# Key transposes of a gated linear attention start at the landing of the values' weights; the fifth key goes into the gated output's buffer

## The chip, the cores and the metric

The kernel runs on the 8 cores of one Trainium2 chip. Every core does the same program on one sequence of the batch of 8, with no traffic between cores. The metric is the device time of the slowest core, in microseconds. A core has a matmul engine (TensorE, PE in the profile), a vector engine (VectorE, DVE), a scalar engine (ScalarE, ACT), GpSimd (POOL) and SyncE (SP), which here only issues transfers. All of them wait for each other on semaphores.

## The reference, cut to what matters

```
def _gla_mixer(x, w_in, w_gate_up, b_gate, gn, w_out):      # per sequence: 2048 tokens, D = 1024
    q, k, v, r, gl = split(x @ w_in)                         # 512 | 512 | 1024 | 1024 | 16 columns
    log_a = log_sigmoid(gl @ w_gate_up + b_gate) / 16
    cum   = cumsum(log_a) within chunks of 64 tokens;  tot = its last row
    k_dec = k * exp(tot - cum)                               # each key decayed to its chunk's end
    upd   = k_dec^T v  for each chunk and head               # 4 heads, dk 128, dv 256
    state = exp(tot) * state + upd                           # chunk after chunk
    o     = q @ state                                        # read with the state after the chunk
    o     = rmsnorm_per_head(o) * gn * silu(r)
    return o @ w_out

x = x + _gla_mixer(rmsnorm(x), ...);   x = x + conv_ffn(rmsnorm(x))      # layer 0
x = x + short_conv_mixer(rmsnorm(x));  x = x + conv_ffn(rmsnorm(x))      # layer 1, then a final rmsnorm
```

`v` are the values, `r` is the out-gate (`silu(r)` multiplies the output). Both have 1024 columns of `w_in` of their own.

## The kernel before, in words

A core keeps its 2048 tokens as 16 tiles of 128. The attention comes first and ends at about 290 us of the span; the two feed-forward layers and the short convolution follow, and the change doesn't touch them.

Tokens are also taken in four segments of 512 (four tiles). For a segment `s` the queries and keys of each head `h` are computed transposed, with the features on the partitions and the tokens along the row, since the decays are cumulative along the tokens. A key of a segment and head has a number, `m = 4 * s + h`. DVE multiplies it with its decays (`key`, L1676) and writes 128 x 512 values in bf16 into the buffer `KEYS[m]`. For the update of the state it must stand with the tokens on the partitions, so SP issues a transposing transfer from `KEYS[m]` into the tensor `QK`, which lies in `X` (`turn_k`, L449; rows `X<-gl_s`, `X<-gl_ot`, `X<-ffn_ga`, `X<-gl_of` of the profile, by the buffer that the key lies in). The first 12 keys (segments 0 to 2) are made ahead of the tile loop, the last 4 within it.

The list `KEYS` (L282 to L286) has no memory of its own: it lends buffers whose real use comes later. The state `gl_s` lends four places, the transposed outputs `gl_ot` four, the scratch area `ffn_ga` three (`KDT`), and the gated output `gl_of` (`OF`) one. `kturned(m)` (L414) names the semaphore that tells when key `m` has been transposed. For the first 12 keys there is one semaphore for each segment, and it is waited on at the full count of its four keys.

The tile loop, for each tile `i`, does: the values (`value`, L856 with `hh` as weights), the out-gate (`gate_out`, L856 with `wring` as weights), the update of the state (`update`, L887, which uses the transposed keys), the state itself on DVE (`state`, L1693 and L1697), its cast on ACT (`cast`, L1300), the reading of the state by the queries (`read`, L903), the squares for the norm on ACT (L1308), their power on POOL (L539, L542), and the gated output on DVE (`gated`, L1707), which writes `gl_of`. SP transposes `gl_of` into `gl_ot` (`turn_of`, L468), and PE multiplies it with `w_out` (`out`, L911).

What sets the order around the change: every engine has a program of its own, written out by hand, and works it off strictly in order. SP issues four tiles of `x`, then waits on a weights' semaphore (L474), then issues the 12 transposes, then goes on with the tile loop. The weights' transfers are issued by POOL (queue q0): the queries' and keys' columns, tiles of `x`, the values' columns (`hh<-a_w_in`, L620, semaphore `d_wv`), the out-gate's (`wring<-a_w_in`, L622, semaphore `d_wr`), and then the rows of `w_out` (L592, semaphores `d_wo`), which DVE scales into place (`weight_out`, L1682). SP's transfers run in queue q1.

A buffer that was lent has to be free before its real use. In PE's `update`, `gl_s` is free when the segment's keys are transposed. `gated(0)` on DVE is the first to write `gl_of`, so it waits (L1703). `turn_of(0)` and `turn_of(1)` on SP are the first to write `gl_ot`, so they wait too (L466).

Of the kernel before, what the change touches and what calls it, by code (L numbers as in the profile page):

```python
# [156 lines left out]
def own(i):  # L157

    return (0, 1) if i % 2 == 0 else (2, 3)
# [21 lines left out]
class Prog:  # L181
# [29 lines left out]
    def buffers(self):  # L211
# [71 lines left out]
        for buf in (self.S[:].rearrange("p h v -> p (h v)").bitcast(BF16), ot[:, 0, :], ot[:, 1, :]):  # L283
            for c in range(buf.shape[1] // 512):
                self.KEYS.append(buf[:, c * 512:(c + 1) * 512])
        self.KEYS += self.KDT + [self.OF[:, 0:512]] + self.KDT + [self.KDT[0]]  # L286

    def semaphores(self):
        s = self.nc.alloc_semaphore
# [142 lines left out]
    def sp_program(self):  # L432
        sp = Eng(self.nc.sync)
        dma = self.nc.sync.dma_start
        turn = self.nc.sync.dma_start_transpose
        X, QK = self.X, self.QK

        def gamma(n, g, before):
            sp.wait_ge(self.v_sc, before)
            dma(out=self.GB[g][:], in_=self.gam_d[n:n + 1, :].to_broadcast([128, D])).then_inc(self.d_gam[g], 16)  # L440

        def ask_x(i):
            dma(out=self.home(i), in_=self.xv[i]).then_inc(self.d_x[i], 16)

        def turn_k(s, h):
            m = 4 * s + h
            sp.wait_ge(self.v_k, m + 1)
            sem, _ = self.kturned(m)
            turn(out=QK[:, s * 4:s * 4 + 4, 512 + h * 128:512 + (h + 1) * 128], in_=self.KEYS[m]).then_inc(sem, 16)  # L449

        def load_x(i):
            sp.wait_ge(self.p_o, 2 * (i - 8) + 2)
            dma(out=X[:, i, :], in_=self.xv[i]).then_inc(self.d_x2[i - 8], 16)

        def turn_xn(n):
            i = n % 16
            sp.wait_ge(self.v_sc, n + 1)
            sem, _ = self.turned(n)
            turn(out=self.XN[:, :, i * 128:(i + 1) * 128], in_=self.XTM[n % 3]).then_inc(sem, 16)

        def turn_of(i):
            sp.wait_ge(self.v_of, 4 * i + 4)
            if i >= 2:
                sp.wait_ge(self.p_add, 2 * (i - 2) + 2)
            else:
                sp.wait_ge(*self.kturned(7))  # L466
            sem, _ = self.oturned(i)
            turn(out=self.OT[i % 2], in_=self.OF[:]).then_inc(sem, 16)  # L468

        for i in range(4):  # L470
            ask_x(i)
        dma(out=self.vecs[:], in_=self.vecs_d[:, 0:NV0]).then_inc(self.d_vec, 16)

        sp.wait_ge(self.d_wr, 64)  # L474
        for s in range(3):
            for h in range(4):
                turn_k(s, h)
        for i in range(NTT - 1):
            if i >= 2 and i % 2 == 0:
                load_x(7 + i // 2)  # L480
            turn_of(i)
            if i == 0:

                sp.wait_ge(*self.oturned(0))
                for n in range(12, 14):
                    sp.wait_ge(self.v_wo, n - 6)
                    ask_x(n)
                gamma(1, 1, 0)
            for w, h in EXTRA.get(i, []):
                if w == "k":  # L490
                    turn_k(3, h)
            if i == 2:
                for n in (12, 13):
                    sp.wait_ge(self.v_sc, n + 1)
                    ask_x(n + 2)
            for n in NORMS.get(i, []):
                turn_xn(n)
        load_x(15)
        turn_of(15)
        for i in range(13, 16):  # L500
            turn_xn(NF0 + i)
        sp.wait_ge(self.v_scan, 8)
        sp.wait_ge(self.p_gl, 4)
        dma(out=self.taps, in_=self.vecs_d[:, NV0:NV]).then_inc(self.d_taps, 16)
        gamma(2, 0, NF0)
        for i in range(NTT):
            turn_xn(NB + i)
        gamma(3, 1, NB)
        for i in range(NTT):
            turn_xn(NF1 + i)  # L510
        gamma(4, 0, NF1)
        for i in range(NTT):
            sp.wait_ge(self.v_sc, NFIN + i + 1)
            dma(out=self.ov[i], in_=X[:, i, :]).then_inc(self.d_out, 16)
# [1120 lines left out]
    def dve_gla(self):  # L1635
        dve = self.dve
# [63 lines left out]
        def gated(i):  # L1700
            g = i % 2
            dve.wait_ge(self.g_rso, i + 1)
            dve.wait_ge(*(self.oturned(i - 1) if i else self.kturned(11)))  # L1703
            for h in range(HEADS):
                dve.wait_ge(self.a_r, 2 * i + h // 2 + 1)
                hs = slice(h * 256, (h + 1) * 256)
                vector.scalar_tensor_tensor(self.OF[:, hs], PS[:, own(i)[h // 2], (h % 2) * 256:(h % 2 + 1) * 256],  # L1707
                                            self.RSO[g][:, h:h + 1], self.SR[g][:, hs], ALU.mult, ALU.mult).then_inc(
                    self.v_of, 1)
# [75 lines left out]
        for i in range(NTT - 1):  # L1785
            if i - 2 in GATES:
                scan(3, GATES[i - 2])
            gated(i)
            if i == 0:
                for kc in range(4, 8):  # L1790
                    weight_out(kc)
                dve.wait_ge(self.v_wo, 8)
                unmask()
            else:
                state(i + 1, 0)
                state(i + 1, 1)
            for w, h in EXTRA.get(i, []):
                if w == "q":
                    query(3, h, extra_bank("q", h))
                elif w == "k":  # L1800
                    key(3, h, extra_bank("k", h))
            if i >= 1:
                for n in range(2):
                    self.dve_add(PH_GLA, i - 1, n, own(i)[n])
            for n in NORMS.get(i, []):
                self.dve_scale(n, PH_GLA)
        gated(15)
        self.dve_unit(0, 0, 6)
        self.dve_scale(NF0 + 13, PH_GLA)
# [244 lines left out]
```

## Time and profile before

| | us |
|---|---|
| median of 3 runs | 1376.19 (1375.19 to 1377.46) |
| the profiled execution's own time | 1374.89 |
| span of its slowest core (core 3) | 1373.4 |
| spans of the 8 cores | 1369.3 to 1373.4 |
| PE busy | 1344.8 (98% of the span) |
| DVE busy | 1030.0 (75%) |
| ACT busy | 644.6 (47%) |
| POOL busy | 207.9 (15%) |

The span is from a core's first to its last instruction; the profiled execution's own time is 1.5 us longer than it. PE is busy nearly all the time, at its full granted clock but for a few stretches, so the time that can move lies in PE's few idle stretches and in the stretches at half clock. Since the slowest core counts, a wait that only some cores have is worth what it adds to the slowest of them.

### The profile page before, as it was taken

The page shows a single profiled execution, that of the slowest core. Times are in us where ns is not written, and L with a number is a line of the kernel's source. Part 1 is how long each engine was busy: PE and PEld are TensorE (multiplying, and loading weights), DVE is VectorE, ACT ScalarE, POOL GpSimd, SP SyncE. Part 2 cuts the span into 40 slices and gives each one's busy share as a digit, 9 for nine tenths or more (in the row PEclk, how much of TensorE's full clock was granted, in tenths as well). Part 3 has the DMA queues.
Part 4 walks back from the last instruction along what each step waited for, and adds up shares of the span by engine and source line. Part 5 has one row for each costly group of instructions (what it writes and reads, how often), then busy time and mean ns, then how long its engine had stood idle before and what let it go on. Part 6 is the DMA issues. An engine that isn't in the chain of part 4 may idle for free.

```text
span 1373.4 us, 20336 instructions; the slowest of 8 cores (1369.3 to 1373.4 us)
## 1 busy us (share of the span) xinstructions
PE 1344.8 (98%) x6418; PEld 604.9 (44%) x6418; DVE 1030.0 (75%) x1381; ACT 644.6 (47%) x1139; POOL 207.9 (15%) x319
## 2 busy tenths in 40 slices
PE   7999999999999999999999999999999999999997
PEld 3434444444444444444444444444444444444443
DVE  5766666667898788977795555676789888897778
ACT  5756775644530555035563333345452055503556
POOL 6222121201201121012000001000111012101200
PEclk9999999999999999999999999999999999999999
DMA  9986423925651764445555334256175166434525
GB/s 200 207 168 125 84 55 69 132 54 86 89 82 16 101 78 67 63 61 66 85 113 77 47 47 62 35 109 104 18 97 79 19 97 78 69 55 62 76 58 219
DMA packets 139641, 116.98 MB, mean 85 GB/s; under 512 B 85009, under 2 KB 118033, under 8 KB 139538
## 3 DMA queue, kind: packets, MB, share of 16 engines
q0 software_dynamic: 53552, 76.79, 37.9%
q1 hardware_dynamic: 85984, 38.90, 13.2%
q8 instruction: 54, 0.88, 0.3%
q14 instruction: 49, 0.40, 0.1%
q10 hardware_dynamic: 2, 0.00, 0.0%
HBM read 155.74 MB, written 8.39 MB: 120 GB/s over the span
## 4 chain that ended last, share of the span: by engine, by line
PE 75%; DVE 8%; DMA 5%; issue 5%; ACT 4%; SPq 2%; POOL 1%; DVEq 0%; ACTq 0%; POOLq 0%
PE PS L1002 18%; PE PS L1019 15%; PE PS L1133 13%; PE PS L1154 12%; PE PS L1081 5%; PE PS L856 4%; PE PS L1167 4%; PE PS L911 3%; DVE ffn_ga L1865 3%; DMA wring<-a_w_in 3%; DVE ffn_ga L1869 2%; SPq L449 1%; PE PS L773 1%; ACT ffn_ga L1429 1%; DMA gl_ot<-gl_of 1%
## 5 line engine op out<-in xcount | busy, mean ns | idle before, releaser
L1002 PE MATMUL PS<-xn,wring 128*128 128x512 bf16 x1664 | 362.7, 379 | 0.0
L1002 PEld LDWEIGHTS PS<-xn,wring 128*128 128x128 bf16 x1664 | 162.8, 98 | 196.3 <-issue 0.2
L1154 PE MATMUL PS<-xn,wring 128*128 128x512 bf16 x768 | 165.9, 379 | 0.0
L1429 ACT ACTIVATE ffn_ga<-ffn_ga 128x1024 f32<-128x1024 f32 x88 | 93.0, 1057 | 151.6 <-DVE ffn_ga L1869 151.5
L1444 ACT ACTIVATE ffn_ga<-PS 128x512 f32<-128x512 f32 x72 | 42.8, 595 | 226.0 <-PE PS L1019 226.0
L1584 DVE TENSOR_TENSOR X<-X,PS 128x512 f32<-128x512 f32 x224 | 139.5, 682 | 6.6 <-PE PS L1133 6.3
L1019 PE MATMUL PS<-xn,wring 128*128 128x512 bf16 x576 | 130.2, 379 | 0.0
L1154 PEld LDWEIGHTS PS<-xn,wring 128*128 128x128 bf16 x768 | 75.1, 98 | 90.6
L1133 PE MATMUL PS<-wring,hh 128*128 128x512 bf16 x512 | 113.1, 379 | 1.8 <-DVE hh L1909 1.8
L1528 DVE TENSOR_TENSOR X<-X,PS 128x512 f32<-128x512 f32 x128 | 84.2, 683 | 29.8 <-PE PS L911 16.8
L1909 DVE TENSOR_TENSOR hh<-ffn_ga,PS 128x1024 bf16<-128x1024 f32 x52 | 63.5, 1221 | 49.4 <-ACT ffn_ga L1429 49.2
L1217 ACT ACTIVATE xtm<-X 128x1024 bf16<-128x1024 f32 x68 | 71.9, 1057 | 58.8 <-DVE X L1528 49.6
L1019 PEld LDWEIGHTS PS<-xn,wring 128*128 128x128 bf16 x576 | 56.4, 98 | 68.0
L567 POOL DMA_DIRECT2D wring<-f_w_up x40 | 22.1, 560 | 414.7 <-PE PS L1002 183.8
L1081 PE MATMUL PS<-wring,hh 128*128 128x512 bf16 x384 | 83.2, 379 | 0.0
L1133 PEld LDWEIGHTS PS<-wring,hh 128*128 128x128 bf16 x512 | 49.8, 98 | 63.1 <-issue 3.7
L580 POOL DMA_DIRECT2D wring<-f_w_up x36 | 43.5, 1443 | 215.8 <-DMA wring<-f_w_up 215.8
L1632 DVE SCALAR_TENSOR_TENSOR xtm<-X,rst,gamma 128x1024 bf16<-128x1024 f32 x48 | 61.4, 1280 | 10.5 <-ACT rst L1227 7.0
L1865 DVE SCALAR_TENSOR_TENSOR ffn_ga<-ffn_ga,vecs_sb 128x1024 f32<-128x1024 f32 x44 | 56.4, 1281 | 13.8 <-ACT ffn_ga L1421 13.0
L1865 DVE SCALAR_TENSOR_TENSOR ffn_ga<-ffn_ga,gl_misc 128x1024 f32<-128x1024 f32 x44 | 56.4, 1281 | 13.6 <-ACT ffn_ga L1421 12.4
L856 PE MATMUL PS<-wring,xn 128*128 128x512 bf16 x256 | 60.5, 380 | 1.7 <-ACT gl_v L1284 1.7
L1697 DVE SCALAR_TENSOR_TENSOR gl_s<-gl_s,gl_dec,PS 128x256 f32<-128x256 f32 x124 | 52.7, 476 | 12.1 <-ACT gl_sb L1300 5.1
(162 smaller groups left out, 1919.5 us busy)
## 6 DMA issues: line engine op xcount, KB each, us to landing
wring<-f_w_up POOLq DMA_DIRECT2D x80, 256.0 KB, 8.5
wring<-f_w_up POOLq DMA_DIRECT2D x40, 512.0 KB, 9.5
wring<-f_w_down POOLq DMA_DIRECT2D x44, 256.0 KB, 9.5
X<-x SPq DMA_DIRECT2D x16, 512.0 KB, 4.5
out<-X SPq DMA_DIRECT2D x16, 512.0 KB, 2.6
wring<-b_w_in POOLq DMA_DIRECT2D x12, 512.0 KB, 9.8
X<-x POOLq DMA_DIRECT2D x8, 512.0 KB, 15.9
wring<-a_w_in POOLq DMA_DIRECT2D x8, 256.0 KB, 14.7
```

Of the source, the lines that this page charges most:

```text
L856: ins = mm(PS[:, b, :], XN[:, kc, i * 128:(i + 1) * 128], w(kc), start=(kc == 0), stop=(kc == KC - 1))
L1002: ins = mm(self.PS[:, b0 + t, :], w[:, gu, 2 * jb + kc // 4, kc % 4 * 128:(kc % 4 + 1) * 128], self.XN[:, kc, c:c + 512], start=(kc == 0), ...
L1019: ins = mm(PS[:, bank, :], w[:, gu, slot, k * 128:(k + 1) * 128], right(k), start=(start and k == 0), stop=(k == 3), skip_group_check=(not ...
L1081: ins = mm(self.PS[:, banks[k % 8], :], self.H[:, c, i * 128:(i + 1) * 128], self.row(("d", layer, t, c))[:, n * 512:(n + 1) * 512], start ...
L1133: ins = mm(self.PS[:, banks[q], :], left, right, start=(n == 0 and r in (0, 1, 3)), stop=(n == 3), skip_group_check=(r in (2, 4, 5, 6)))
L1154: ins = mm(self.PS[:, PBC[q % 8], :], w[:, kc, (j % 2) * 128:(j % 2 + 1) * 128], self.XN[:, kc, tt * 512:(tt + 1) * 512], start=(kc == 0), ...
L1217: scalar.activation(squared, src, AF.Square, scale=1.0 / 32.0, accum_out=ss).then_inc(self.a_ss, 1)
L1429: self.nc.scalar.activation(A[:], A[:], AF.Silu).then_inc(self.a_silu, 1)
L1528: self.nc.vector.tensor_tensor(xs, xs, self.PS[:, b, :], ALU.add).then_inc(self.v_add, 1)
L1584: vector.tensor_tensor(xs, xs, self.PS[:, banks[q], :], ALU.add).then_inc(self.v_add, 1)
L1865: self.nc.vector.scalar_tensor_tensor(A[:], G[:, 1:1025], self.vcol("f_conv%d1" % layer, j), A[:], ALU.mult, ALU.add).then_inc(self.v_t1, 1)
L1909: vector.tensor_tensor(self.H[:, hj, hh * 1024:(hh + 1) * 1024], A[:], self.PS[:, bu:bu + 2, :], ALU.mult).then_inc(self.v_h, 1)
```

## The change

Three things, in three places. The order of the buffers in `KEYS` becomes: keys 0 to 3 in `gl_s` as before, key 4 in `gl_of`, keys 5 to 8 in `gl_ot`, keys 9 to 11 in `ffn_ga`; keys 12 to 15 stay where they were. SP's wait ahead of the 12 transposes is on the values' weights and no longer on the out-gate's. And the two waits that guard the lent buffers follow the new order: `gated(0)` waits for key 4 (by the segment's semaphore, so for keys 4 to 7) and no longer for key 11 (keys 8 to 11); `turn_of(0)` and `turn_of(1)` wait for key 8 (so for keys 8 to 11) and no longer for key 7 (keys 4 to 7).

```
-        self.KEYS += self.KDT + [self.OF[:, 0:512]] + self.KDT + [self.KDT[0]]
+        self.KEYS = self.KEYS[0:4] + [self.OF[:, 0:512]] + self.KEYS[4:8] + self.KDT + self.KDT + [self.KDT[0]]
...
             if i >= 2:
                 sp.wait_ge(self.p_add, 2 * (i - 2) + 2)
             else:
-                sp.wait_ge(*self.kturned(7))
+                sp.wait_ge(*self.kturned(8))
...
-        sp.wait_ge(self.d_wr, 64)
+        sp.wait_ge(self.d_wv, 64)
         for s in range(3):
             for h in range(4):
                 turn_k(s, h)
...
             dve.wait_ge(self.g_rso, i + 1)
-            dve.wait_ge(*(self.oturned(i - 1) if i else self.kturned(11)))
+            dve.wait_ge(*(self.oturned(i - 1) if i else self.kturned(4)))
```

SP's instructions from its first to the first transposes of the tile loop: the 12 transposes of keys in the middle are named by the buffer that they read (`gl_s`, `gl_ot`, `ffn_ga`, `gl_of`), and `+` and `-` are the program changed and before.

```order
 L472 DMA vecs_sb<-vecs 128x102
 L449 DMA_TRANSPOSE X<-gl_s 128x4x128 x4
+L449 DMA_TRANSPOSE X<-gl_of 128x4x128
 L449 DMA_TRANSPOSE X<-gl_ot 128x4x128 x4
 L449 DMA_TRANSPOSE X<-ffn_ga 128x4x128 x3
-L449 DMA_TRANSPOSE X<-gl_of 128x4x128
 L468 DMA_TRANSPOSE gl_ot<-gl_of 128x8x128
```

The transpose that reads `gl_of` moves from the twelfth place among the keys to the fifth, and seven others move back by one place. There are as many as before.

DVE where it writes keys 3 to 11 before the change (L1676; L1653 are the decays' scans, L1663 queries, L1682 the rows of `w_out`):

```order
30 L1676 TENSOR_TENSOR gl_s<-PS,ffn_ga 128x512
31 L1632 SCALAR_TENSOR_TENSOR xtm<-X,ffn_ga,gamma 128x1024
32 L1653 SCALAR_TENSOR_TENSOR ffn_ga<-gl_mask,ffn_ga 128x1040
33 L1676 TENSOR_TENSOR gl_ot<-PS,ffn_ga 128x512 x2
...
41 L1663 TENSOR_SCALAR X<-PS 128x4x128
42 L1676 TENSOR_TENSOR ffn_ga<-PS,ffn_ga 128x512 x3
43 L1676 TENSOR_TENSOR gl_of<-PS,ffn_ga 128x512
44 L1682 TENSOR_SCALAR hh<-X,vecs_sb 128x1024 x2
```

The same stretch of DVE in the changed kernel:

```order
30 L1676 TENSOR_TENSOR gl_s<-PS,ffn_ga 128x512
31 L1632 SCALAR_TENSOR_TENSOR xtm<-X,ffn_ga,gamma 128x1024
32 L1653 SCALAR_TENSOR_TENSOR ffn_ga<-gl_mask,ffn_ga 128x1040
33 L1676 TENSOR_TENSOR gl_of<-PS,ffn_ga 128x512
34 L1676 TENSOR_TENSOR gl_ot<-PS,ffn_ga 128x512
...
42 L1663 TENSOR_SCALAR X<-PS 128x4x128
43 L1676 TENSOR_TENSOR gl_ot<-PS,ffn_ga 128x512
44 L1676 TENSOR_TENSOR ffn_ga<-PS,ffn_ga 128x512 x3
45 L1682 TENSOR_SCALAR hh<-X,vecs_sb 128x1024 x2
```

Each instruction keeps its place and only its destination is another. PE, ACT and POOL have the same instructions in the same order.

## Rows read from the trace of the kernel before

**Rows 1.** All cores: span from first to last instruction, mean granted clock.
```profile
core 0: 1370.3 us, clock 0.996
...
core 3: 1373.4 us, clock 0.995
...
core 6: 1372.8 us, clock 0.995
```

**Rows 2.** Chain of waits, core 3, first 130 us: start, us, what.
```profile
32.44 34.65 DMA wring<-a_w_in
...
88.53 3.88 DMA X<-gl_of
```

**Rows 3.** Timeline, core 3, DVE: start us, us, engine, line, operation [idle before <-releaser].
```profile
89.94 0.87 DVE L1697 SCALAR_TENSOR_TENSOR gl_s<-gl_s,gl_dec,PS 128x256 f32<-128x256 f32 x2 [0.55 <-ACT gl_sb L1300]
92.57 1.66 DVE L1707 SCALAR_TENSOR_TENSOR gl_of<-PS,ffn_ga,gl_sr 128x256 bf16<-128x256 f32 x4 [1.76 <-DMA X<-gl_of]
```

**Rows 4.** Timeline, core 3, PE.
```profile
77.29 1.89 PE L856 MATMUL PS<-wring,xn 128*128 128x512 bf16 x8
...
84.94 0.63 PE L903 MATMUL PS<-gl_sb,X 128*64 128x256 bf16 x8
...
92.08 0.63 PE L903 MATMUL PS<-gl_sb,X 128*64 128x256 bf16 x8 [2.08 <-ACT gl_sb L1300]
93.60 5.30 PE L856 MATMUL PS<-hh,xn 128*128 128x512 bf16 x16 [0.89 <-DVE gl_of L1707]
```

**Rows 5.** Stretches of 1 us, core 3: busy by engine, then PEclk (granted clock), DMA, GB/s.
```profile
93.00:94.00 1.00, 0.40 (x2) 0.22 (x3) 1.00 (x4) 0.82 (x5) 0.00 (x0) 1.00 0.00 0
...
95.00:96.00 1.00, 1.00 (x4) 0.40 (x3) 1.00 (x2) 0.03 (x1) 0.66 (x2) 0.50 0.61 106
```

**Rows 6.** Timeline, core 0, PE.
```profile
92.13 0.63 PE L903 MATMUL PS<-gl_sb,X 128*64 128x256 bf16 x8 [2.08 <-ACT gl_sb L1300]
92.69 3.63 PE L856 MATMUL PS<-hh,xn 128*128 128x512 bf16 x16
```

**Rows 7.** Timeline, core 6, PE.
```profile
94.34 0.63 PE L903 MATMUL PS<-gl_sb,X 128*64 128x256 bf16 x8 [2.08 <-ACT gl_sb L1300]
95.38 3.61 PE L856 MATMUL PS<-hh,xn 128*128 128x512 bf16 x16 [0.42 <-DVE gl_of L1707]
```

**Rows 8.** Line L620, core 3: issues (ns; first and last start, us) and landing.
```profile
L620 POOL DMA_DIRECT2D hh<-a_w_in x4: 741/745/756, 27.4 to 29.6; - x4
...
DMA to landing us min/median/max: 17.4/21.1/25.5
```

**Rows 9.** Timeline, core 3, DVE, where keys are written.
```profile
62.64 1.29 DVE L1676 TENSOR_TENSOR gl_ot<-PS,ffn_ga 128x512 bf16<-128x512 f32 x2 [0.78 <-ACT ffn_ga L1276]
...
74.11 0.69 DVE L1676 TENSOR_TENSOR gl_of<-PS,ffn_ga 128x512 bf16<-128x512 f32 x1 [0.97 <-PE PS L773]
```

**Rows 10.** Line L449, core 3: the key transposes from issue to landing.
```profile
DMA to landing us min/median/max: 2.4/5.2/13.1
```

**Rows 11.** DMA queues, core 3, 67.2 to 93 us: packets, MB, share of 16 engines.
```profile
q0 software_dynamic: 986, 3.57, 55.7%
q1 hardware_dynamic: 6528, 1.57, 47.5%
```

**Rows 12.** DMA queues, core 3, 66 to 69 us.
```profile
q0 software_dynamic: 262, 0.94, 104.7%
```

**Rows 13.** Timeline, core 3, POOL: the third row of w_out issued.
```profile
64.55 0.53 POOL L592 DMA_DIRECT2D ffn_ga<-a_w_out  x1 [0.19 <-issue]
```

**Rows 14.** DMA issues, core 3, 63 to 66 us: KB each, median us to landing.
```profile
ffn_ga<-a_w_out POOLq DMA_DIRECT2D x1, 512.0 KB, 7.7
```

**Rows 15.** Timeline, core 3, DVE: rows of w_out, then the first state.
```profile
76.04 0.75 DVE L1682 TENSOR_SCALAR hh<-ffn_ga,vecs_sb 128x1024 bf16<-128x1024 f32 x1
79.83 1.42 DVE L1693 COPY gl_s<-PS 128x256 f32<-128x256 f32 x4 [3.05 <-PE PS L887]
```

**Rows 16.** Timeline, core 3, ACT: the last cast ahead of the first reading.
```profile
83.70 0.62 ACT L1300 CAST gl_sb<-gl_s 128x512 bf16<-128x512 f32 x1 [0.17 <-DVE gl_s L1697]
```

More of the change, by code:

```diff
@@ L285, in buffers @@
                 self.KEYS.append(buf[:, c * 512:(c + 1) * 512])
-        self.KEYS += self.KDT + [self.OF[:, 0:512]] + self.KDT + [self.KDT[0]]
+        self.KEYS = self.KEYS[0:4] + [self.OF[:, 0:512]] + self.KEYS[4:8] + self.KDT + self.KDT + [self.KDT[0]]
     def semaphores(self):
@@ L465, in turn_of @@
             else:
-                sp.wait_ge(*self.kturned(7))
+                sp.wait_ge(*self.kturned(8))
             sem, _ = self.oturned(i)
@@ L472, in sp_program @@
         dma(out=self.vecs[:], in_=self.vecs_d[:, 0:NV0]).then_inc(self.d_vec, 16)
-        sp.wait_ge(self.d_wr, 64)
+        sp.wait_ge(self.d_wv, 64)
         for s in range(3):
@@ L1702, in gated @@
             dve.wait_ge(self.g_rso, i + 1)
-            dve.wait_ge(*(self.oturned(i - 1) if i else self.kturned(11)))
+            dve.wait_ge(*(self.oturned(i - 1) if i else self.kturned(4)))
             for h in range(HEADS):
```

## The prediction, made before the changed kernel ran

> **What bounds the kernel now.** I read the cores' spans first, since the slowest counts. Core 3 has 1373.4 us and core 6 1372.8; core 0 stands for those that have about 1370.5 [rows 1]. PE is busy nearly throughout, so I ask what made core 3 about 3 us longer than core 0, and go to its chain of waits in the first 130 us. There the chain leaves PE: it is the transfer of the out-gate's weights, 34.65 us from 32.44 to 67.1, then SP's twelve transpose issues, then the landing of the last, 3.88 us from 88.53 to 92.4 [rows 2]. The timeline of DVE says who waited: the state of tile 1 is done at 90.8, and the gated output of tile 0 starts only at 92.57, after 1.76 us of idle time put down to the transpose of the key in `gl_of` [rows 3]. On PE two idle stretches follow closely: 2.08 us for the cast of the state, up to 92.08, and 0.89 us for the gated output, up to 93.60 [rows 4].
>
> The 2.08 us stand in core 0 as well (92.13), so they belong to the chain of state and casts and not to the transposes. Core 0 has no second wait, and its 16 value matmuls start at 92.69 and take 3.63 us [rows 6]. On core 3 the same 16 take 5.30 us [rows 4]. The stretches say why: at 93 to 94 us the granted clock is 1.00 with PE busy for 0.40 us, and at 95 to 96 us it is 0.50, the lower of the two levels, 1.2 GHz [rows 5]. So the late transpose costs core 3 0.89 + (5.30 - 3.63) = 2.56 us of PE time. Core 6 waits 0.42 us at the same place, with 16 matmuls in 3.61 us, so at full clock [rows 7]. These two are the longest cores.
>
> **The change part by part.** *The earlier start of the transposes.* The values' weights are issued from 27.4 to 29.6 us, the longest taking 25.5 to land, so `d_wv` is complete by 55.1 at the latest [rows 8]; before, SP began at 67.1 [rows 2]. The gain in start is 12.0 us. It can't all be used: keys 6 and 7 are written by 63.9, and key 11 only by 74.8 [rows 9]. The last transpose is thus issued at 74.8 at the earliest instead of 88.5; with 5.2 us to landing in the median it is there at 80.0, and with the longest of before, 13.1 us, at 87.9 [rows 10].
>
> *The exchange of buffers and the wait of the gated output.* It now asks for keys 4 to 7 only. Their last is issued at 63.9 and lands by 69 in the median, by 77.0 with the longest. The gated output is free otherwise at 90.8 [rows 3], so more than 13 us are left and this wait goes on all cores. What is late next is the state of tile 1 ahead of it on DVE itself, which ends at 90.8. Then the gated output runs from about 90.9; its first two heads (half of its 1.66 us) are done by 91.8 [rows 3], and PE, which is in the reading of tile 1 until 92.71 [rows 4], doesn't wait. The stretch then looks like core 0's [rows 6]. As the two idle stretches don't add up any more, I expect full clock too, as on cores 0 and 6. Gain: 2.56 us on core 3, 0.42 on core 6, nothing on core 0 and its like.
>
> *The new wait of `turn_of(0)`* for keys 8 to 11. SP stands there with x tiles, a gamma row and the next transposes queued behind. The gated output ends at about 92.6, and the keys have landed by 87.9 even at the longest, so it costs nothing; if they landed as late as before (92.4 [rows 2]) it would still be covered.
>
> *DVE's writes* go to another buffer with the same shape: nothing.
>
> *What the moved transposes take from the weights.* This is the cost. They run now while the out-gate's weights land and the first rows of `w_out` follow in the same queue. Priced by the DMA time of a transpose: from 67.2 to 93 us the twelve took 47.5% of 25.8 us, 1.02 us each [rows 11]; charged with every stall of that stretch, 25.8 us less 3.57 MB at 0.94 MB per 3 us (11.4 us), 14.4 / 12 = 1.2 us each [rows 11, 12]. Eight keys are written before 67.1. So the out-gate's weights land 0 us later (if the transposes fit into gaps) to 8 x 1.2 = 9.6 us later, by 1.02 us it is 8.2: 75.3, at most 76.7. PE needs them at 77.29 [rows 4]: no wait. That cover is 0.6 us at the worst end, and each us beyond is a us of PE on all cores.
>
> The next need is tighter. The third row of `w_out` is issued at 64.55 and lands after 7.7 us, at 72.3 [rows 13, 14]. One of the eight transposes had run by then before, so seven come in front: 7.1 us, landing at 79.4, at the worst price (8.4 us) at 80.7. DVE scales it (0.75 us) ahead of the first state, which starts at 79.83 [rows 15]: so the state starts at 80.15, 0.3 us late, at the worst end 81.4, 1.6 us late. Behind it the cast ends at 84.32, and PE reads at 84.94 [rows 16, 4]: 0.6 us of slack. Cost 0 by my value, 0 to 1.0 us as bounds, plus up to 1.67 us if the clock falls to its lower level over it as it did on core 3 [rows 4]. I take 0: the 0.3 us are covered, and before the change, too, copies and transposes ran side by side.
>
> The Trainium skill ("DMA: Bandwidth & Descriptors", on issuing engines not being separate DMA queues) says that all transfers end up on the same 16 DMA engines and interleave there, whoever issued them; by that rule the work is only moved, and the 8.2 us above are owed in full. Its section "Where 436 GB/s comes from" says that copies from HBM are bound by the HBM side and transfers within SBUF by the fabric; by that one the transposes would run partly in gaps that the copies leave, and the delay would be under 8.2 us. No run here shows yet which holds; neither changes the sum.
>
> *Sum for the profiled execution.* Core 3: 1373.4 - 2.56 = 1370.8. Core 6: 1372.8 - 0.42 = 1372.4, now the slowest: its reading of tile 1 starts at 94.34 against 92.13 on core 0 [rows 7, 6], a lateness of 2.2 us that it had before any of this and that the change leaves. So the slowest core falls by 1373.4 - 1372.4 = 1.0 us, and the execution's own 1374.89 to 1373.9.
>
> The profiled execution is 1.3 us under the median of 1376.19. I can't see which core was slowest in the runs and why. The gain there is between 0 (the slowest is late by its start alone) and 2.56 (it is one like core 3, with none close behind). I take the middle, 1.3 us, also near the 1.0 that this execution gives: 1374.9 us.
>
> **The rivals.**
> *Nothing to gain (gain 0 to 0.4).* The slowest core of a run is mostly one that started late, as core 6 here. For it: core 6 is only 0.6 us behind core 3. Against: a late core also gets its transposes late (its wait is 0.42). Time 1376.0.
>
> *More to gain.* In each run one core has the wait with half clock on top of a late start, as core 3's loss on top of core 6's lateness: 2.56 and a little more, 2.9 us. For it: the runs are up to 1377.46, 2.6 above the profiled one. Against: of the two cores that wait only one shows the half clock. Time 1373.3.
>
> *Slower: the third row of `w_out` comes late and holds up the first state on all cores.* The price is the worst end above plus the clock: 1.0 + 1.67 = 2.7 us, and with it up to 0.9 us more, if the DMA engines stall more under the two loads than the 1.2 us each tell. That makes 3.6 on core 6's 1372.4, so 1376.0 against 1373.4: 2.6 slower, 1378.8. It decides once that row lands after 79.7 (79.83 less the 0.75 of the scaling plus the 0.6 of slack). For it: my own value, 79.4, is only 0.3 us away. Against: it needs the full time of seven transposes to go in front of it.
>
> *The change doesn't do what it says*: the eighth transpose still lands too late for the gated output. It would have to land 27 us after its key, twice the longest seen. Time 1376.2; I give it nearly nothing.
>
> **How the numbers follow.** A measurement here tells 0.2% (2.75 us) from no change: faster is under 1373.4, slower over 1378.9. Chances: forecast (gain 0.5 to 2.6 us) 0.50; nothing to gain 0.20; more to gain 0.15; slower by the row of `w_out` 0.13, the other 0.02. Faster: the greater part of "more" and a small tail of the forecast, 0.15. Slower: that rival's mean is just inside the bound, so somewhat under half of it, 0.06. Same: 0.79. The range leaves out the far halves of the two outer cases: from 1373.2 to 1377.6, which is the forecast less 1.7 and plus 2.7. It takes in 1.4 us of the cost on all cores, so its upper end covers the bound of 1.0.
>
> **What the changed profile will show.** The first transpose issued at about 55 us and the last at about 75 to 80. No idle time of DVE ahead of the gated output of tile 0 put down to a key, on any core, and it starting within 0.3 us of the end of the state. PE's 16 value matmuls behind the reading of tile 1 in 3.6 us with no idle time before them, and granted clock 1.00 from 90 to 100 us on core 3. The out-gate's weights landing 5 to 8 us later, by 76 us, with PE not waiting for them. Core 3 no longer apart from cores 0 to 2. The prediction is wrong if PE or DVE waits for a weight's transfer between 75 and 85 us, if another wait of about 2 us appears at the gated output, or if the spans of all cores move rather than those of one or two.

## The result, and the profile after

The change makes the kernel slower. The changed kernel takes 1385.47 us in the median of 6 runs, the kernel before 1375.69 us on the same chip; the ratio is 1.0059 with a 95% interval of 1.0045 to 1.0073. That is about 8 to 10 us lost, where I had forecast 1.3 us gained and a range up to 1377.6. (Single executions in which one whole die ran slow, as the one of 1513 us, are left out of the ratios here and below.)

The cores' spans of the profiled execution, which took 1384.58 us:

```profile
core 0: 1383.0 us, clock 0.994
core 1: 1375.8 us, clock 0.994
core 2: 1379.2 us, clock 0.993
core 3: 1380.9 us, clock 0.995
core 4: 1382.5 us, clock 0.994
core 5: 1371.1 us, clock 0.995
core 6: 1382.4 us, clock 0.992
core 7: 1372.0 us, clock 0.996
```

Before, core 0 had 1370.3 and the slowest core 1373.4 [rows 1]. Now core 5 is as fast as before (1371.2 there), core 7 loses 2.7 us, and the other six lose 5 to 13 us. The loss is not a cost that each core pays but something that most of them fall into.

Core 0 shows it most plainly. Its chain of waits (start, us, what):

```profile
30.06 25.95 DMA hh<-a_w_in
...
65.32 21.76 DMA X<-gl_s
```

The chain now starts the transposes at 56 us, as the change says, and then stays for 21.76 us in one single transpose, that of key 3. The longest of core 3 had been 13.1 us before [rows 10]. The timeline of SP on core 0 shows how its issues go (start us, us, what, count):

```profile
56.14 14.18 SPq L449 DMA_TRANSPOSE X<-gl_s  x4
70.41 5.52 SPq L449 DMA_TRANSPOSE X<-gl_of  x1
76.02 18.78 SPq L449 DMA_TRANSPOSE X<-gl_ot  x4
94.89 6.92 SPq L449 DMA_TRANSPOSE X<-ffn_ga  x3
```

The same core before the change:

```profile
65.62 5.30 SPq L449 DMA_TRANSPOSE X<-gl_s  x4
71.01 5.96 SPq L449 DMA_TRANSPOSE X<-gl_ot  x4
77.06 5.03 SPq L449 DMA_TRANSPOSE X<-ffn_ga  x3
82.18 3.19 SPq L449 DMA_TRANSPOSE X<-gl_of  x1
```

Twelve transposes that start at 56 are now all issued only at 101.8 us; from a start at 65.6 they had been issued by 85.4. So 9.5 us of earlier start end 16 us later. On PE of core 0:

```profile
87.21 1.04 PE L887 MATMUL PS<-gl_v,X 64*128 64x256 bf16 x8 [8.43 <-DMA X<-gl_s]
88.18 3.60 PE L856 MATMUL PS<-wring,xn 128*128 128x512 bf16 x8
...
96.00 0.63 PE L903 MATMUL PS<-gl_sb,X 128*64 128x256 bf16 x8
...
103.14 0.69 PE L903 MATMUL PS<-gl_sb,X 128*64 128x256 bf16 x8 [2.08 <-ACT gl_sb L1300]
103.76 5.20 PE L856 MATMUL PS<-hh,xn 128*128 128x512 bf16 x16
```

The update of the first state (L887) waits 8.43 us for a key of the first segment, and afterwards PE is slow: 8 matmuls in 3.60 us, which took 1.89 us before [rows 4]. The stretches give the granted clock (busy by engine, then PEclk, DMA share, GB/s):

```profile
84.00:87.00 3.00, 0.00 (x0) 0.00 (x0) 0.00 (x0) 0.00 (x0) 0.53 (x1) 0.50 1.17 119
87.00:90.00 3.00, 2.79 (x13) 1.23 (x14) 1.42 (x4) 0.76 (x2) 0.00 (x0) 0.50 1.26 212
90.00:93.00 3.00, 3.00 (x9) 1.08 (x8) 2.32 (x5) 1.60 (x4) 0.00 (x0) 0.50 0.88 282
```

With PE idle the clock went to 0.50, the level of 1.2 GHz, and stayed there for over 5 us of work. The bill of core 0 adds up: 8.43 us of waiting; 0.43 more for the update; the stretch from the end of the update to the reading at 96.00, 7.8 us instead of 5.3, so 2.5; and the clock low a second time behind the reading of tile 1, 5.20 us against 3.63 [rows 6], so 1.6. Together 13.0; core 0's span is 1383.0 - 1370.3 = 12.7 us longer. Everything is lost before 110 us.

The third row of `w_out`, the rival's, is late too. DVE on core 0:

```profile
80.28 0.75 DVE L1682 TENSOR_SCALAR hh<-X,vecs_sb 128x1024 bf16<-128x1024 f32 x1 [5.88 <-DMA X<-a_w_out]
...
82.82 0.75 DVE L1682 TENSOR_SCALAR hh<-ffn_ga,vecs_sb 128x1024 bf16<-128x1024 f32 x1 [0.35 <-DMA ffn_ga<-a_w_out]
88.36 1.42 DVE L1693 COPY gl_s<-PS 128x256 f32<-128x256 f32 x4 [4.78 <-PE PS L887]
```

It lands at 82.8, ten us later than before [rows 13, 14]. But on this core DVE then waits another 4.78 us for PE, so the keys are what ends last.

That is so on cores 0, 3 and 4, where PE waits 8.43, 5.87 and 7.39 us for a key of the first segment. Core 6, with a span of 1382.4 us one of the three longest, loses its time in another way. Its PE waits for no such key. DVE and PE there:

```profile
91.69 0.75 DVE L1682 TENSOR_SCALAR hh<-ffn_ga,vecs_sb 128x1024 bf16<-128x1024 f32 x1 [4.90 <-DMA ffn_ga<-a_w_out]
...
101.12 1.66 DVE L1707 SCALAR_TENSOR_TENSOR gl_of<-PS,ffn_ga,gl_sr 128x256 bf16<-128x256 f32 x4 [5.14 <-DMA X<-gl_ot]
```

```profile
97.05 1.02 PE L903 MATMUL PS<-gl_sb,X 128*64 128x256 bf16 x8 [4.26 <-ACT gl_sb L1300]
102.14 6.18 PE L856 MATMUL PS<-hh,xn 128*128 128x512 bf16 x16 [4.08 <-DVE gl_of L1707]
```

The fourth row of `w_out` holds up the state of tile 1, and then the gated output waits 5.14 us for a key of the second segment, which is the very wait that the exchange of buffers was to remove. Core 2 shows both too (3.75 and 5.10 us), core 1 mostly the row (4.92 and 1.55 us).

What do the DMA engines do meanwhile? Core 0 of the changed kernel, 75 to 78 us (packets, MB, share of the 16 engines' time):

```profile
q1 hardware_dynamic: 322, 0.08, 85.7%
q0 software_dynamic: 47, 0.17, 45.0%
```

Queue q1 has the transposes (544 packets each), q0 the copies of weights. In 3 us 322 packets of transposes and 47 of copies went through. With hardly a copy beside them, 3 us hold five times the former (before, core 3, 72 to 75 us):

```profile
q1 hardware_dynamic: 1602, 0.39, 65.7%
q0 software_dynamic: 14, 0.06, 16.2%
```

and copies alone reach 262 packets [rows 12]. So 322 / 1602 + 47 / 262 is 0.4 of what the engines passed there, while their share reads as full. A packet of a transpose took 0.02 us of an engine there (65.7% of 48 us by 1602) and takes 0.13 us here (85.7% of 48 us by 322). My price of a transpose, at most 1.2 us, was an average over 25.8 us, good and bad stretches together [rows 11].

### The profile page after: what moved, and what is told of

Same layout as the page of the kernel before. It is cut to its first block, busy times and chain, and to the rows that moved or that the text cites. A ratio compares the mean times of both kernels' runs of the same rounds, so it can differ in the third digit from the quotient of the medians.

```text
span 1382.5 us, 20210 instructions; the slowest of 8 cores (1371.1 to 1383.0 us)
## 1 busy us (share of the span) xinstructions
PE 1337.2 (97%) x6291; PEld 604.9 (44%) x6418; DVE 1030.3 (75%) x1381; ACT 645.1 (47%) x1139; POOL 209.6 (15%) x319
## 4 chain that ended last, share of the span: by engine, by line
PE 79%; DVE 7%; issue 5%; ACT 4%; DMA 3%; POOL 1%; SPq 1%; DVEq 0%; ACTq 0%; POOLq 0%
PE PS L1002 18%; PE PS L1019 15%; PE PS L1133 12%; PE PS L1154 12%; PE PS L1081 5%; PE PS L856 5%; PE PS L1167 4%; PE PS L911 3%; PE PS L773 3%; DVE ffn_ga L1865 3%; DVE ffn_ga L1869 2%; DMA X<-gl_ot 1%; ACT ffn_ga L1429 1%; DMA gl_misc<-a_wgu 1%; SPq L449 1%
## 5 line engine op out<-in xcount | busy, mean ns | idle before, releaser
L1081 PE MATMUL PS<-wring,hh 128*128 128x512 bf16 x376 | 82.8, 379 | 0.4
```

Source lines behind the costliest of these rows:

```text
L1081: ins = mm(self.PS[:, banks[k % 8], :], self.H[:, c, i * 128:(i + 1) * 128], self.row(("d", layer, t, c))[:, n * 512:(n + 1) * 512], start ...
```

## The experiments

The theory at the outset: transposes and copies of weights that are in flight together slow each other far beyond the sum of their own times (mixing). The rivals were the exchange of buffers with its guards, the late rows of `w_out`, and a plain price for each microsecond of earlier start.

| run | starts transposes at | rows of w_out | median us | ratio to before (95%) |
|---|---|---|---|---|
| changed kernel | values' weights (55) | as before | 1385.47 | 1.0059 (1.0045, 1.0073) |
| e1 old buffers | 55 | as before | 1390.63 | 1.0115 (1.0068, 1.0161) |
| e2 | out-gate's weights (67) | as before | 1375.70 | 0.9991 (0.9977, 1.0005) |
| e3 | third row of w_out (72) | as before | 1387.04 | 1.0083 (1.0067, 1.0099) |
| e4 | 55 | rows 0 to 2 after key 3 | 1378.61 | 1.0012 (0.9999, 1.0025) |
| e5 | keys 0 to 3 at 55, rest 67 | as before | 1386.60 | 1.0061 (1.0039, 1.0083) |
| e6 | eight keys written (64) | as before | 1375.17 | 0.9992 (0.9977, 1.0007) |
| e7 | third row of w_out (72) | rows 3 to 7 after key 3 | 1378.83 | 1.0018 (1.0003, 1.0033) |
| e8 | 67 | rows 4 to 7 after key 11 | 1375.77 | 0.9988 (0.9978, 0.9998) |
| e9 | 55 | rows 0 to 2 in SP's queue | 1375.50 | 0.9997 (0.9987, 1.0007) |
| e10 | key 0 at 55, rest 67 | as before | 1376.12 | 1.0002 (0.9990, 1.0014) |
| e11 | 64 | rows 4 to 7 after key 11 | 1376.56 | 1.0002 (0.9990, 1.0013) |

The kernel before ran beside them with medians of 1375.8 to 1377.1 us.

### The change taken apart

e1_wait_only is the kernel before with one line of the change:

```
-        sp.wait_ge(self.d_wr, 64)
+        sp.wait_ge(self.d_wv, 64)
```

> The kernel before, with one edit: SP starts the twelve transposes at the landing of the values' weights; the buffers and both guards stay as they were. Theory (mixing): transposes that are in flight together with the copies of weights slow each other, whatever buffer they read. Then this run shows the same loss as the full change: 1382 to 1388 us, PE waiting 3 to 9 us for a key of the first segment (X<-gl_s) ahead of L887 on most cores. It may be a little slower still, since the gated output waits for the twelfth key here. Rival (exchange): the loss comes from the new order of buffers or the moved guards. Then this run is at 1375 to 1377 us and no core waits for X<-gl_s.

Measured: 1390.63 us, ratio 1.0115. PE waits 8.07 and 9.27 us for `X<-gl_s` on two cores; on three others it is DVE's waits for the rows of `w_out` (up to 6.4 us) and for the twelfth key ahead of the gated output (up to 5.7 us), and three have no such loss. I had expected the wait for a key of the first segment on most cores. The loss is all there with the old buffers. The median lies above the range that I gave, but with four executions between 1384.43 and 1403.37 us that it is larger than the full change's is not shown.

e2_order_only has the rest of the change alone, the order of buffers and the guards, with SP's wait put back:

```
-        sp.wait_ge(self.d_wv, 64)
+        sp.wait_ge(self.d_wr, 64)
```

> The changed kernel with SP's wait put back on the out-gate's weights: only the order of the buffers and the two guards differ from the kernel before. Theory (mixing): nothing of the loss is left, and the wait of the gated output for the key in gl_of is gone, so the slowest core gains what I forecast for that part, 0 to 2.6 us: 1373.5 to 1375.7 us, with no DVE idle time ahead of L1707 put down to a key. Rival (exchange): 1382 to 1388 us as with the full change.

Measured: 1375.70 us, ratio 0.9991 (0.9977 to 1.0005). No loss, and the wait that I had read from the trace is gone on every core. DVE of its slowest core, 7:

```profile
90.85 0.87 DVE L1697 SCALAR_TENSOR_TENSOR gl_s<-gl_s,gl_dec,PS 128x256 f32<-128x256 f32 x2 [0.53 <-ACT gl_sb L1300]
91.64 1.65 DVE L1707 SCALAR_TENSOR_TENSOR gl_of<-PS,ffn_ga,gl_sr 128x256 bf16<-128x256 f32 x4
```

The gated output follows the state with no idle time, where core 3 had waited 1.76 us [rows 3]. The point estimate, -0.09%, is 1.2 us, about what I had put on this part; the interval doesn't tell it from nothing. The rival of the exchange falls, and the start of the transposes is the cause.

### Is a later start better still?

e3_after_wout is the changed kernel with the start put off past the landing of the third row of `w_out`:

```
-        sp.wait_ge(self.d_wv, 64)
+        sp.wait_ge(self.d_wo[2], 16)
```

> The changed kernel with SP's start of the transposes put off until the third row of w_out has landed (about 72 us), so later than before the change. Theory (mixing): the first eight transposes now run with almost no copy in flight, at about 1.2 us each (the issue time), so keys 0 to 3 land by 79 and all twelve by about 90 in spite of the start 5 us later; 1374 to 1377 us, PE waits at most 1 us for X<-gl_s. Rival (amount of work only: each transpose costs a fixed time, and an earlier start can only help): keys 0 to 3 land about 5 us later than before, and PE waits 2 to 4 us for them: 1378 to 1381 us.

Measured: 1387.04 us, ratio 1.0083. Here I missed: I had overlooked that the other five rows are asked for just then. Core 0, PE, and its DMA queues from 84 to 87 us:

```profile
89.55 1.04 PE L887 MATMUL PS<-gl_v,X 64*128 64x256 bf16 x8 [10.22 <-DMA X<-gl_s]
```

```profile
q0 software_dynamic: 248, 0.91, 96.5%
q1 hardware_dynamic: 206, 0.05, 9.9%
```

Beside copies at nearly their full rate (248 packets), the transposes get 206 packets in 3 us. The first segment's four are 2176 packets; 1078 of them had passed by 78 us, only 129 more by 81 and 396 by 84, and key 3 lands at 89.4, so PE waits 10.22 us. From 78 to 81 us the copies had only 121 packets too, with both queues together at 58% of the engines' time; so full engines are not the whole of it, and the rest stays open. That the rival forecast a loss too doesn't help it: its 2 to 4 us don't reach 10.

The counter-trial is e7_after_wout_rest_later: the same start, and POOL asks for the other rows only when keys 0 to 3 are transposed.

```
+        gp.wait_ge(*self.kturned(3))
         for kc in range(3, 8):
             ask_wo(kc)
```

> The late start of e3_after_wout (third row of w_out landed, about 72 us) with one wait more: POOL asks for the other five rows of w_out only when keys 0 to 3 have been transposed. Theory (gap): the first transposes then run with no copy beside them, keys 0 to 3 land by 77 to 79 us, PE waits at most 1 us for them, and the loss of e3_after_wout (11 us) is gone but for the fourth row's later landing: 1375 to 1379 us. Rival (the late start itself is what costs there): PE still waits 8 to 12 us for X<-gl_s, and the time is 1385 to 1390 us.

Measured: 1378.83 us, ratio 1.0018. PE of core 1, where the transposes start at 73.9 us, on core 0 of e3 at 73.4:

```profile
80.44 0.61 PE L888 MATMUL PS<-gl_v,X 64*128 64x256 bf16 x8 [0.45 <-DMA X<-gl_s]
```

Hardly a wait, at as late a start; over the 8 cores PE's longest wait for a key here is these 0.45 us. What is left of the loss goes with small waits of DVE for the late row 3 and for the keys of the second segment (up to 2.0 and 1.7 us); the execution that has the profile took 1375.27 us, less than the median, so the waits behind the median may be longer. So the copies beside the transposes are what costs in e3, and not the start.

### From the other side: the early start with the rows kept away

e4_wout_later is the changed kernel, and POOL asks for the first three rows of `w_out` only when keys 0 to 3 are transposed:

```
+        gp.wait_ge(*self.kturned(3))
         for kc in range(3):
             ask_wo(kc)
```

> The changed kernel with one wait more: POOL asks for the first three rows of w_out only when keys 0 to 3 have been transposed. The first segment's transposes then meet the copies of the out-gate's weights (2 KB packets, cast on the way) alone. Theory (mixing with w_out's 4 KB packets is what starves them): keys 0 to 3 land by 70 to 73 us, the rows of w_out by 80, PE waits under 1 us for X<-gl_s: 1374 to 1378 us. Rival (any full queue of copies starves them): keys 0 to 3 land after 78 us as in the full change, w_out's rows after 84, and the time is 1384 us or more.

Measured: 1378.61 us, ratio 1.0012. The transposes start at 54 us and PE waits for no key on any core. On core 1, 57 to 66 us, and then 66 to 69 us, when the out-gate's weights have landed and no row has been asked for:

```profile
q0 software_dynamic: 620, 1.18, 76.5%
q1 hardware_dynamic: 1081, 0.26, 40.2%
```

```profile
q1 hardware_dynamic: 2324, 0.56, 100.6%
```

Beside the out-gate's weights (2 KB packets) the transposes crawl too: 1081 packets in 9 us, two of twelve. In the free 3 us behind them 2324 packets pass. So the 4 KB packets of the rows are not needed to slow transposes, as I had guessed; a stretch without copies is what lets them pass. The 1.5 us that are left go with DVE's waits for the rows, up to 4.2 us, and on the slowest core with one for a transpose of the gated output, 3.7 us.

e9_wout_on_sp keeps the early start and all transfers, and lets SP issue the three rows, behind the four transposes:

```
         for s in range(3):
             for h in range(4):
                 turn_k(s, h)
+            if s == 0:
+                for kc in range(3):
+                    ...
+                    dma(out=self.WOF[kc], in_=self.a_w_out.rearrange("(j p) c -> j p c", p=128)[kc]).then_inc(
+                        self.d_wo[kc], 16)
```

> The changed kernel, but the first three rows of w_out are issued by SP, right behind the four transposes of the first segment, and no longer by POOL. They then stand in the same queue as the transposes, behind them. Theory (two queues compete for the DMA engines): within one queue they don't alternate; keys 0 to 3 meet only the out-gate's weights, as in e4_wout_later, and land by 68 to 72 us; the three rows land by 76 to 80, PE waits under 1 us for X<-gl_s: 1374 to 1379 us. Rival (copies and transposes in flight together collapse in whatever queue they stand): the transposes of keys 4 to 7 and the rows still hold each other up, the rows land after 82 us, DVE waits for them ahead of the first state, and the time is 1380 us or more.

Measured: 1375.50 us, ratio 0.9997. The loss of the changed kernel is gone, with the transposes started at 53 to 56 us. Core 3, SP, and its queues from 66 to 69 us:

```profile
66.15 1.20 SPq L449 DMA_TRANSPOSE X<-gl_of  x1
67.39 6.78 SPq L449 DMA_TRANSPOSE X<-gl_ot  x4
```

```profile
q1 hardware_dynamic: 1248, 0.73, 123.6%
q0 software_dynamic: 5, 0.01, 1.1%
```

Transposes and rows now stand one behind the other in q1, and 0.73 MB pass in 3 us. In the changed kernel the same four keys, 5 to 8, took 18.78 us to issue on core 0, here 6.78 on core 3. The Trainium skill ("DMA: Bandwidth & Descriptors", section on issuing engines not being separate DMA queues) says that transfers run on the same 16 engines whoever starts them, and that starting them from several engines saves only issue time. Here moving three copies from one issuer to another was worth 8 to 10 us; the measurement decides. What it changed is the queue, and with it the order: each row is issued behind the four transposes. It is issued a little later too, from 64.1 us on core 0 instead of 62.8, and no run moves only that. e4 gets most of the same by a wait.

### How many transposes, and when

e5_seg0_early starts only the four transposes of the first segment early:

```
         for s in range(3):
+            if s == 1:
+                sp.wait_ge(self.d_wr, 64)
             for h in range(4):
                 turn_k(s, h)
```

> The changed kernel, but only the four transposes of the first segment start at the landing of the values' weights; the other eight wait for the out-gate's weights. Theory (a transpose moves fast only in a stretch without copies, beside copies it gets about one packet for one of theirs): by 67 us the four have had 700 to 1000 of their 2176 packets, the rest goes beside the first rows of w_out and in the gap behind them; keys 0 to 3 land by 72 to 77 us, PE waits for them at most 1 us, and the time is 1374 to 1379 us. Rival (any transpose that starts before 67 us is what costs, by delaying the out-gate's weights and w_out): 1382 us or more, with keys 0 to 3 after 80 us.

Measured: 1386.60 us, ratio 1.0061, the whole loss. I missed again: a rate of one packet for one would have brought the keys in by 77 us. Instead, on core 3, from 66 to 69 us, and on PE:

```profile
q1 hardware_dynamic: 295, 0.08, 133.3%
q0 software_dynamic: 18, 0.05, 11.6%
```

```profile
84.04 1.03 PE L889 MATMUL PS<-gl_v,X 64*128 64x256 bf16 x8 [5.61 <-DMA X<-gl_s]
```

Neither queue moves: 295 and 18 packets in 3 us, at a share over 100%, 0.22 us of an engine for each packet of a transpose. This is no sharing but a collapse, and on this core it comes as the rows of `w_out`, asked for at 62.5 to 64.3 us, come up while the four transposes are under way. e4 has the same four transposes and the same weights up to there, has no rows, and passes 2324 packets. The rival named in the expectation, that any early start costs through the landing of weights, is met in its number; e4, e9 and e10, with early starts and next to no loss, speak against it.

e10_one_early starts the transpose of key 0 alone:

```
             for h in range(4):
+                if (s, h) == (0, 1):
+                    sp.wait_ge(self.d_wr, 64)
                 turn_k(s, h)
```

> The changed kernel, but only the transpose of key 0 starts at the landing of the values' weights; the other eleven wait for the out-gate's weights. Theory A (backlog: what costs is the number of transposes still unfinished when the rows of w_out join the queue): one transpose is done or nearly so by 67 us, so the rest runs as in e2_order_only: 1374 to 1377 us, no wait of PE for X<-gl_s. Theory B (any transpose among the out-gate's copies pulls the 16 DMA engines out of step, and they stay so): nearly the loss of e5_seg0_early, 1380 to 1387 us, PE waiting 3 us or more for X<-gl_s on some cores.

Measured: 1376.12 us, ratio 1.0002, and no core waits for a key of the first segment. One transpose among the out-gate's copies does no harm that lasts. That is what theory A forecast, and theory B falls; that the backlog as such decides is not shown by it (see what stays open, below).

e6_at_key8 starts all twelve between the two starts:

```
         sp.wait_ge(self.d_wv, 64)
+        sp.wait_ge(self.v_k, 8)
         for s in range(3):
```

> The changed kernel with SP's start of the twelve transposes put off until eight keys are written (about 63.5 us), between the two starts (55 and 67). Theory (gap): the four keys need the gap between the first three rows of w_out and the other five, at about 72 to 75 us. With three to four us of transposes ahead of it the rows land 2 to 4 us later and the gap closes for some cores: between, 1376 to 1384 us, with PE waiting 0 to 8 us for X<-gl_s by core. Rival (each us of earlier start costs the same): 1374 + 12/12 x 3.5, so about 1378 on all cores alike, with similar waits on each core.

Measured: 1375.17 us, ratio 0.9992 (0.9977 to 1.0007), below the range that I gave and the rival's. No core waits for a key. At 63.3 to 66 us the out-gate's weights are all but in. The twelve transposes and the first rows now run side by side, and both move; core 5 from 66 to 69 us:

```profile
q0 software_dynamic: 230, 0.81, 110.7%
q1 hardware_dynamic: 337, 0.09, 16.2%
```

The free stretch behind the rows is used, 2091 packets on core 0 from 72 to 75 us. The loss has an edge between 56 and 63 us and is not so much for each microsecond.

### A version that is better than both?

e8_order_rest_later is e2 with rows 4 to 7 asked for when all keys are transposed:

```
         for kc in range(3, 8):
+            if kc == 4:
+                gp.wait_ge(*self.kturned(8))
             ask_wo(kc)
```

> e2_order_only (new order of buffers, start at the out-gate's weights) with one wait more: POOL asks for rows 4 to 7 of w_out only when all twelve keys have been transposed. Theory (gap): with only row 3 beside them the twelve transposes are issued at about 1.2 us each, the last by 83 us instead of 87 to 91, and all have landed by 86; rows 4 to 7 land by 94, just in time. The slowest core is set by its start, so the time stays where e2_order_only is, 1373.5 to 1376.5 us. Rival (rows 4 to 7 now come too late for DVE behind the first gated output): 1377 to 1380 us, with DVE waiting for w_out at L1682.

Measured: 1375.77 us, ratio 0.9988 (0.9978 to 0.9998). SP on core 0, the last three keys:

```profile
80.10 3.85 SPq L449 DMA_TRANSPOSE X<-ffn_ga  x3
```

Three in 3.85 us, where each had taken up to 3.95 us on core 3 before, with rows beside it. This is the only version whose interval lies below 1, by 0.02% at its near end, and the point estimate is about 1.6 us. Among eleven variants one such interval can come by chance, so it is not shown to be faster. e11_key8_rest_later adds the start at eight keys:

```
         sp.wait_ge(self.d_wv, 64)
+        sp.wait_ge(self.v_k, 8)
...
+            if kc == 4:
+                gp.wait_ge(*self.kturned(8))
             ask_wo(kc)
```

> e6_at_key8 and e8_order_rest_later together: the twelve transposes start when eight keys are written (about 63.5 to 66 us), and rows 4 to 7 of w_out are asked for when all twelve keys are transposed. Theory (gap): the transposes end 1 to 3 us earlier than in e8_order_rest_later and the rows land in time, so DVE's waits for rows of w_out behind the first gated output (0.4 to 2.6 us there) shrink; the slowest core is set by its start, so 1373.5 to 1376 us, faster than the kernel before by 0.1% if at all. Rival (the earlier start meets the first rows and loses the gap on some runs): 1376 to 1380 us.

Measured: 1376.56 us, ratio 1.0002 (0.9990 to 1.0013): no gain, and its median falls in the rival's range, though its interval doesn't tell it from e8. The rival's mechanism shows as well. On cores 3, 6 and 7, three of the four longest, PE waits for a key of the first segment again, as here on core 6:

```profile
81.77 0.61 PE L890 MATMUL PS<-gl_v,X 64*128 64x256 bf16 x8 [2.03 <-DMA X<-gl_s]
```

So the earlier start still costs a little where it meets the rows.

## Why the prediction was wrong, point by point

*The bound read from the trace* was right. The wait of the gated output for the key in `gl_of` was real, and e2 takes it away. It is small beside the scatter of the slowest core, as I said: -0.09%, not told from nothing.

*The exchange of buffers and the guards* cost nothing by themselves (e2), as predicted. But in the changed kernel the gated output was to be free of keys on all cores, with more than 13 us left. On five cores it waits for one of the second segment, 1.5 us on cores 1 and 7, 2.2 on core 4, 5.1 on cores 2 and 6. This fails by the same step as the next.

*The earlier start.* I took the landing times of before (5.2 us in the median of all sixteen, 5.6 over these twelve, 13.1 at most) for the transposes at their new place, and let the last land at 80.0, at most 87.9. This is the step that failed. Those times belong to transposes that began as the out-gate's weights ended, and that had a free stretch at 72 to 75 us. At the new place that of key 3 takes 21.8 us on core 0, and the last of the twelve is issued at 100.6 to 101.8. The trace of before holds stretches of either kind, 1602 packets beside 14 copies from 72 to 75 us and 60 beside 62 from 81 to 84 on core 3, and I averaged over them.

*The price of a transpose.* I charged DMA time, 1.02 to 1.2 us each, as if work were only moved, and let eight pass before 67 us. For the out-gate's weights the bounds held, by luck: on core 0 they land by 70.0 us (65.5 before), 4.5 later, with my value 8.2 and bounds of 0 to 9.6, and PE didn't wait for them. But 1.7 of the 4.5 us come from a later issue, and by 66 us only 538 packets of transposes had passed, one transpose and not eight. For the third row of `w_out` I had 79.4, at most 80.7; it was 82.8 on core 0. And for keys 0 to 3 I had no term at all: I checked which of the moved work delays the weights, and not what the weights do to the moved work. The update of the first state needs all four keys at about 79 us; before the change key 3 had landed 3 us ahead on core 5 (77.2, needed at 80.3). That is the wait that decided on cores 0, 3 and 4, 8.43 us on core 0, and with what followed at the lower clock it was 13 us.

*The rival on the slower side* had a neighbouring mechanism (the third row) at 2.7 to 3.6 us, a third of the loss, and a chance of 0.13. Its place was wrong for cores 0, 3 and 4: there PE waits for keys, and the row's lateness is covered. On cores 2 and 6 it is met, with 0.5 and 1.0 us of PE waiting for the cast ahead of the first reading. The fourth row, which neither I nor the rival priced, costs more: on cores 1, 2 and 6 PE waits 3.1 to 4.3 us ahead of the reading of tile 1, where it had waited 2.08 before.

*The clock.* I expected fewer falls to the lower level and there were more. From 76 to 106 us the granted clock was 0.79 to 0.89 on the six cores with long waits and 1.00 on cores 5 and 7.

*The signs I named*: DVE waits for rows of `w_out` between 75 and 85 us on seven cores, DVE waits 2 to 5 us ahead of the gated output on three, and six spans move. PE's longest waits are for keys, which I had not named.

What stays open is why the engines collapse, and what exactly sets it off. The loss comes when the first segment's transposes have run beside the out-gate's weights from 55 us and then meet the first rows (the changed kernel, e1, e5); e3 loses where its late transposes meet the other rows. It stays small with one early transpose (e10), with the rows in SP's queue (e9) or with the rows held back (e4). But a backlog of transposes when rows start in the other queue is not enough: in e6 two are issued and none has passed a packet when the rows come up on core 5, and both queues move. Nor is the collapse new. The kernel before has it on core 3 from 81 to 84 us, with transposes and rows both waiting:

```profile
q0 software_dynamic: 62, 0.24, 84.2%
q1 hardware_dynamic: 60, 0.01, 4.7%
```

There it catches keys that nobody needs for some us, and it costs that core 1.76 us of DVE's time at the gated output [rows 3], by the sum of the prediction 2.56 us of PE's. What the early start changes is also which transfers it catches: the keys of the first segment and the first rows. Rates of 0.13 to 0.22 us for a packet that takes 0.02 us nearly alone look like engines that wait for each other, but no run here shows what for. Two or three early transposes were not tried.

## What to carry to other kernels

A duration of a transfer belongs to what was in flight with it: before moving a transfer, look at the packets of each queue in short windows at the old place and at the new one, and ask what the work there does to the moved one, not only the reverse. A start put earlier, into a stretch in which the DMA engines are already full, buys nothing and can end later; a wait that looks late may be what keeps two kinds of transfers apart. Where small transposes and large copies must both pass and something close behind waits for them, let them run one behind the other, in one queue or by a semaphore; that took the loss away here in e4, e7 and e9, or most of it.

## What the runs showed of the hardware

Transposes of 128 x 512 bf16 (544 packets each) passed at 1602 and 2324 packets in 3 us with few or no copies beside them, at 206 and 337 beside copies at nearly full rate, and at 295 with the copies down to 18 in the collapse. One and the same program loses by it on some cores and not on others: in the changed kernel cores 5 and 7 come off with spans of 1371.1 and 1372.0 us, while core 0 has 1383.0.
